# A hybrid attention and RWKV layer on eight cores: the query stage dissolved into the compression's block and the first pair of attention

## The edit

The stage `project_own` is gone. The query weights are loaded as they are during `project_tokens`, and the own tokens' high and low parts are added up there. In the compression's block eight plain fp32 products give the queries, ahead of the hidden products, and their norm and transposition are interleaved with the compression's steps; head sums and the first pair's scores move towards the block's end, and the last four units (the gate units) are loaded there. In attention, behind the first window scores, eight plain fp32 products give the gates, and ScalarE takes their tanh from PSUM. Blank lines are left out of the diff.

```diff
--- before.py
+++ after.py
@@ -455,7 +455,7 @@
 TOK_PARTS = [slice(c, c + 2) for c in (6, 4, 2, 0)]
-def project_tokens(nc, sems, A, PS, VT, U, RAW, W, own, ahead):
+def project_tokens(nc, sems, A, PS, VT, U, RAW, W, U_OWN, HALF_RT, w_own, QUERY_RAW, own_loaded, small, small_in):
@@ -464,17 +464,25 @@
     WIDTH = [TOKC if t == QT else 4 * HD for t in range(NQT)]
     with ExitStack() as ctx:
         sem = stage_semaphores(sems, "t_")
-        product, copied, tanh, hi, lo, used = (sem(n) for n in ("product", "out", "tanh", "hi", "lo", "used"))
+        product, copied, tanh, hi, lo = (sem(n) for n in ("product", "out", "tanh", "hi", "lo"))
         block = ctx.enter_context(nc.Block(no_gpsimd_drain=True))
         @block.sync
         def _(sp):
-            for u in range(ahead):
-                if u == own.early:
-                    sp.wait_ge(sems("u_toklo"), 1)
-                if u == own.early + 3:
-                    sp.wait_ge(lo, len(TOK_PARTS) - 1)
-                own.load(sp, u)
+            def load(u):
+                sp.dma_start(QUERY_RAW[u], w_own[u].rearrange("p (c n) -> p c n", c=2)).then_inc(own_loaded[u], 16)
+            load(0)
+            load(1)
+            sp.wait_ge(sems("u_toklo"), 1)
+            for place, source in small:
+                sp.dma_start(place, source).then_inc(small_in, 16)
+            sp.wait_ge(lo, len(TOK_PARTS) - 1)
+            for u in range(2, QUERY_UNITS):
+                load(u)
+            sp.wait_ge(small_in, 16 * len(small))
+            for u in range(QUERY_UNITS):
+                sp.wait_ge(own_loaded[u], 16)
         @block.tensor
         def _(pe):
@@ -494,15 +502,14 @@
                                          stop=c == final)
                     if c == final:
                         last.then_inc(product, 1)
-                if k == 1:
-                    last.then_inc(used, 1)
         @block.vector
         def _(dve):
             for k, part in enumerate(TOK_PARTS[1:]):
                 dve.wait_ge(hi, k + 1)
                 dve.tensor_tensor(W[:, 1, part], RAW[:, part], W[:, 0, part].bitcast(F32), ALU.subtract).then_inc(lo, 1)
-            own.rest(dve, 0)
+            dve.tensor_tensor(U_OWN, hi_of(U)[:, :, OWN_COLS].bitcast(F32), lo_of(U)[:, :, OWN_COLS].bitcast(F32), ALU.add)
+            dve.tensor_scalar(HALF_RT, RT[:, QT:QT + 1], 0.5, None, ALU.mult)
             for t in range(NQT):
                 dve.wait_ge(product, t + 1)
                 dve.tensor_scalar(VT[:, t, 0:WIDTH[t]], PS[:, t, 0:WIDTH[t]], RT[:, t:t + 1], None, ALU.mult).then_inc(copied, 1)
@@ -513,8 +520,6 @@
         def _(act):
             for part in TOK_PARTS[1:]:
                 act.activation(W[:, 0, part], RAW[:, part], ACT.Copy).then_inc(hi, 1)
-            act.wait_ge(used, 1)
-            own.round(act, 0)
             act.wait_ge(copied, NQT)
             act.activation(VT[:, QT, 256:TOKC], VT[:, QT, 256:TOKC], ACT.Tanh, scale=0.5).then_inc(tanh, 1)
@@ -597,111 +602,31 @@
 OWN_UNITS = 8
+QUERY_UNITS = 4
 FRONT_UNITS = 4
 GATE_BLOCKS = 2
-def project_own(nc, sems, A, PS, stream, ahead, U, NSA, Q, GATES, small, U_OWN, HALF_RT):
+def compress(nc, sems, A, WK, PS, NSA, KEYC, VC, masks_in, MASKS, w1_in, POS, W2, SUM_BY, RJ, SPREAD, spread_by, LORA, lora_in, R, Q_, U_OWN, QUERY_RAW, GATE_RAW, w_own, own_loaded):
+    BLOCKS = 2 * NCMP
+    COLS = BLOCKS + 1
+    MASKS_IN = WK.at(2304, KEYS)
+    W1 = WK.at(6144, 2, 16, CMP_HID)
+    KV = WK.at(10240, 2, 16, COLS)
+    H = WK.at(14336, 2, BLOCKS)
+    Q = WK.at(14592, 2, BLOCKS)
+    SQC = WK.at(14848, NCMP)
+    KR = WK.at(14848 + NCMP, NCMP)
+    BIAS, NEXT = WK.at(14848 + 2 * NCMP, 2), WK.at(14850 + 2 * NCMP, 1)
     RT = A.at(O_RT, NQT)[:, QT:QT + 1]
     GAINS = A.at(O_SMALL, 3)
     HEAD = A.at(O_SMALL + 24, NH)
-    SQ = Q[:, 1, :]
-    N_UNITS = OWN_UNITS
+    QUERIES, Q_SQ = Q_[:, 0, :], Q_[:, 1, :]
     heads = lambda x: x.rearrange("p (h d) -> p h d", d=HD)
-    with ExitStack() as ctx:
-        sem = stage_semaphores(sems, "q_")
-        out, squared, summed, root, inverse, normed, turned, gain, small_in = (sem(n) for n in (
-            "out", "squared", "summed", "root", "inverse", "normed", "turned", "gain", "small"))
-        block = ctx.enter_context(nc.Block(no_gpsimd_drain=True))
-        @block.sync
-        def _(sp):
-            for place, source in small:
-                sp.dma_start(place, source).then_inc(small_in, 16)
-            for u in range(ahead, N_UNITS):
-                stream.load(sp, u)
-            sp.wait_ge(small_in, 16 * len(small))
-        @block.tensor
-        def _(pe):
-            for u in range(N_UNITS):
-                g, k = divmod(u, 4)
-                if k == 0 and g >= 2:
-                    pe.wait_ge(out, g - 1)
-                stream.products(pe, u, PS[:, g % 2, :], U, 2 * k, OWN_COLS, k == 0, k == 3)
-                if u == N_UNITS - 1:
-                    pe.wait_ge(normed, 1)
-                    for j in range(PAIRS):
-                        last = pe.transpose(PS[:, 2, j * P:(j + 1) * P], Q[:, 0, j * P:(j + 1) * P], cst(A, "ident"))
-                    last.then_inc(turned, 1)
-        @block.scalar
-        def _(act):
-            def gates(g):
-                stream.wait_used(act, 4 * g + 3)
-                act.activation(GATES[:, g - 1, :], PS[:, g % 2, :], ACT.Copy, scale=RT).then_inc(out, 1)
-            for u in range(1, N_UNITS):
-                stream.round(act, u)
-                if u == 6:
-                    act.wait_ge(out, 1)
-                    act.activation(SQ, Q[:, 0, :], ACT.Square).then_inc(squared, 1)
-                if u == 7:
-                    act.wait_ge(summed, 1)
-                    act.activation(HEAD, HEAD, ACT.Sqrt, scale=1.0 / HD, bias=cst(A, "eps")).then_inc(root, 1)
-                if u % 4 == 2 and u >= 10:
-                    gates(u // 4 - 1)
-            gates(N_UNITS // 4 - 1)
-        @block.vector
-        def _(dve):
-            def queries():
-                stream.wait_used(dve, 3)
-                dve.tensor_scalar(Q[:, 0, :], PS[:, 0, :], RT, None, ALU.mult).then_inc(out, 1)
-            dve.tensor_scalar(GAINS, par(A, KG, 3), par(A, QG), HD ** -0.5, ALU.mult, ALU.mult).then_inc(gain, 1)
-            for u in range(1, N_UNITS):
-                stream.rest(dve, u)
-                if u == 2:
-                    dve.tensor_tensor(U_OWN, hi_of(U)[:, :, OWN_COLS].bitcast(F32), lo_of(U)[:, :, OWN_COLS].bitcast(F32), ALU.add)
-                    dve.tensor_scalar(HALF_RT, RT, 0.5, None, ALU.mult)
-                if u == 5:
-                    queries()
-                if u == 6:
-                    dve.wait_ge(squared, 1)
-                    dve.tensor_reduce(HEAD, heads(SQ), axis=AX.X, op=ALU.add).then_inc(summed, 1)
-                if u == 7:
-                    dve.wait_ge(root, 1)
-                    dve.reciprocal(HEAD, HEAD).then_inc(inverse, 1)
-                    dve.wait_ge(inverse, 1)
-                    dve.tensor_tensor(heads(Q[:, 0, :]), heads(Q[:, 0, :]), HEAD.unsqueeze(2).to_broadcast([P, NH, HD]),
-                                      ALU.mult).then_inc(normed, 1)
-            dve.wait_ge(gain, 1)
-            dve.wait_ge(turned, 1)
-            for kind in (CMP, SLC, WIN):
-                dve.tensor_scalar(queries_of(NSA, kind), PS[:, 2, :].rearrange("p (j n) -> p j n", n=P),
-                                  GAINS[:, kind:kind + 1], None, ALU.mult)
-def compress(nc, sems, A, WK, PS, NSA, KEYC, VC, masks_in, MASKS, w1_in, POS, W2, SUM_BY, GATES, RJ, SPREAD, spread_by, LORA, lora_in, R):
-    BLOCKS = 2 * NCMP
-    COLS = BLOCKS + 1
-    MASKS_IN = WK.at(18000, KEYS)
-    W1 = WK.at(6144, 2, 16, CMP_HID)
-    KV = WK.at(10240, 2, 16, COLS)
-    H = WK.at(16576, 2, BLOCKS)
-    Q = WK.at(17088, 2, BLOCKS)
-    SQC = WK.at(17856, NCMP)
-    KR = WK.at(17856 + NCMP, NCMP)
-    BIAS, NEXT = WK.at(17856 + 2 * NCMP, 2), WK.at(17858 + 2 * NCMP, 1)
     low, high = slice(0, 64), slice(64, 128)
     HIDDEN = PS[:, 6:8, 0:COLS]
     SQ = [WK.at(at, HALF) for at in (4096, 4608, 5120, 5632, 0, 512, 21696)] + [RJ[:, 13, HALVES[0]]]
@@ -715,6 +640,8 @@
         spread_in, lora_loaded, squared, sums, clamped, root = (
             sem(x) for x in ("spreadin", "loraloaded", "rsquared", "rsums", "rclamped", "rroot"))
         masked, empty = (sem(x) for x in ("masked", "empty"))
+        q_product, q_out, q_squared, q_summed, q_root, q_inverse, q_normed, q_turned, gain, q_ready = (sem(x) for x in (
+            "qproduct", "qout", "qsquared", "qsummed", "qroot", "qinverse", "qnormed", "qturned", "gain", "qready"))
         block = ctx.enter_context(nc.Block(no_gpsimd_drain=True))
         @block.gpsimd
@@ -728,37 +655,58 @@
             sp.dma_start(MASKS_IN, masks_in).then_inc(masks, 16)
             sp.dma_start(SPREAD, spread_by).then_inc(spread_in, 16)
             sp.dma_start(LORA, lora_in.rearrange("p (x n) -> p x n", x=2)).then_inc(lora_loaded, 16)
```

(108 more changed lines are left out.)

## The computation

```python
u = rms_norm(x, mix_norm)                 # (1024, 1024), float32
proj = u @ w_in
q, kc, vc, ks_, vs_, kw, vw, nsa_g = split(nsa part of proj)      # q: 8 heads of 64
g_a, g_b = split(gate part of proj)       # 1024 columns each

qh = rms_norm(q by head, q_gain)
k_cmp = rms_norm(compress_blocks(heads(kc), cmp_pos[0], cmp_w1[0], cmp_w2[0]), k_gain[0])
v_cmp = compress_blocks(heads(vc), cmp_pos[1], cmp_w1[1], cmp_w2[1])
# compress_blocks: gelu((63 blocks of 32 tokens + pos), flattened, @ w1) @ w2
# attention of qh over compressed, selected and window keys, summed with nsa_g as y_a
kk = kk * rsqrt(max(sum(kk * kk, per head), 1e-24))                # in the RWKV mixing, y_b
merged = sigmoid(g_a) * (y_a @ w_attn_branch) + sigmoid(g_b) * (y_b @ w_rwkv_branch)
x = x + merged @ w_out
x = x + square(relu(rms_norm(x, ffn_norm) @ w_ffn_up)) @ w_ffn_down
```

## Where the time went without the edit

| what | value |
|---|---|
| median of 3 runs | 674.19 us (667.85 to 692.24) |
| profiled execution's own time | 664.9 us |
| span of its slowest core | 662.7 us (all cores 652.6 to 662.7) |
| granted clock, mean by core | 0.950 to 0.969 |
| busy: PE, DVE, ACT | 86%, 61%, 43% of the span |
| 198 to 204.5 us: PE busy, granted clock | 5.17 of 6.50 us, 1.00 |
| 204.5 to 218 us | 12.20 of 13.50 us, 1.00 |
| 218 to 226 us | 4.70 of 8.00 us, 0.66 |
| 226 to 231 us | 5.00 of 5.00 us, 0.86 |
| 231 to 239 us | 8.00 of 8.00 us, 1.00 |
| 239 to 252 us | 5.45 of 13.00 us, 0.71 |
| 252 to 290 us | 33.69 of 38.00 us, 0.92 |

### One profiled run, no edit

One profiled execution on the slowest core, in us unless ns is written; L12 is line 12 of the kernel. 1 busy time (PEld: TensorE's weight loads), 2 busy tenths in 40 slices (PEclk: granted clock), 3 DMA queues, 4 the chain that ended last, 5 costly groups with the idle time before them and its releaser, 6 DMA issues. The chain is left out here.

```text
span 662.7 us, 16151 instructions; the slowest of 8 cores (652.6 to 662.7 us)
## 1 busy us (share of the span) xinstructions
PE 570.7 (86%) x6994; PEld 450.3 (68%) x6994; DVE 401.3 (61%) x649; ACT 287.7 (43%) x441; POOL 131.8 (20%) x106
## 2 busy tenths in 40 slices
PE   3999999999898768977787888787887678999996
PEld 2878788888796355662466777676654456778885
DVE  3861337927418746867664556555424497899994
ACT  5721201011215535654534444444213565878782
POOL 0031211314300010215365454353000000000000
PEclk9999999999999787999879988998899898999999
DMA  8522121112462523000310102011042598699970
GB/s 236 187 63 64 32 53 44 52 44 63 119 206 62 160 88 123 2 1 1 106 57 3 37 4 94 8 66 36 4 160 72 175 303 295 213 317 341 327 260 33
DMA packets 21701, 74.77 MB, mean 113 GB/s; under 512 B 2560, under 2 KB 3456, under 8 KB 21248
## 3 DMA queue, kind: packets, MB, share of 16 engines
q1 hardware_dynamic: 21488, 73.71, 34.8%
q10 hardware_dynamic: 144, 0.04, 0.0%
HBM read 73.21 MB, written 0.52 MB: 111 GB/s over the span
## 5 line engine op out<-in xcount | busy, mean ns | idle before, releaser
L339 PE MATMUL psum<-u,split 128*128 128x512 f32 (+1 forms) x248 | 93.5, 377 | 13.5 <-DVE u L394 10.7
L576 DVE TENSOR_TENSOR last_split<-kept,last_split 128x1024 fp32r<-128x1024 f32 x80 | 93.3, 1219 | 4.0 <-ACT last_split L571 4.0
L340 PE MATMUL psum<-u,split 128*128 128x512 f32 (+1 forms) x248 | 92.3, 372 | 0.0
L341 PE MATMUL psum<-u,split 128*128 128x512 f32 (+1 forms) x248 | 92.2, 372 | 0.0
L571 ACT ACTIVATE last_split<-kept 128x1024 fp32r<-128x1024 f32 x80 | 78.4, 1051 | 0.0
L285 ACT ACTIVATE split<-raw 128x1024 fp32r<-128x1024 f32 x16 | 17.0, 1061 | 117.3 <-PE psum L341 110.9
L269 POOL TENSOR_TENSOR split<-raw,split 128x1024 fp32r<-128x1024 f32 x16 | 40.3, 2523 | 132.5 <-ACT split L285 132.5
L339 PEld LDWEIGHTS psum<-u,split 128*128 128x128 f32 x248 | 47.4, 191 | 23.5 <-DVE u L394 10.7
L583 PE MATMUL psum<-last_split,own_split 128*128 128x512 f32 x144 | 58.7, 408 | 5.1 <-DVE own_split L2208 2.2
L585 PE MATMUL psum<-last_split,own_split 128*128 128x512 f32 x144 | 57.2, 397 | 0.0
L584 PE MATMUL psum<-last_split,own_split 128*128 128x512 f32 x144 | 57.1, 396 | 0.0
(11 more groups left out here) (307 smaller groups left out, 1162.5 us busy)
## 6 DMA issues: line engine op xcount, KB each, us to landing
kept<-w_last SPq DMA_DIRECT2D x80, 512.0 KB, 7.2
raw<-w_first SPq DMA_DIRECT2D x16, 512.0 KB, 4.0
kept<-w_own SPq DMA_DIRECT2D x11, 512.0 KB, 5.7
tiles_rk<-x SPq DMA_DIRECT2D x8, 512.0 KB, 12.1
raw<-w_own SPq DMA_DIRECT2D x4, 512.0 KB, 8.6
kept<-w SPq DMA_DIRECT2D x2, 1024.0 KB, 8.5
attn_tiles<-w_tok SPq DMA_DIRECT2D x1, 1120.0 KB, 9.3
tiles_rk<-w_own SPq DMA_DIRECT2D x2, 512.0 KB, 6.1
```

Source lines behind the costliest of these rows:

```text
L339: pe.matmul(out, W[:, s, 0, c, :], hi_of(U)[:, c, cols], start=c == 0, stop=False)
L340: pe.matmul(out, W[:, s, 0, c, :], lo_of(U)[:, c, cols], start=False, stop=False)
L341: last = pe.matmul(out, W[:, s, 1, c, :], hi_of(U)[:, c, cols], start=False, stop=c == KC - 1)
L576: dve.tensor_tensor(W[:, 1], self.raw[self.raw_slot(u)[0]], W[:, 0].bitcast(F32), ALU.subtract).then_inc(self.split, 1)
```

## Timing with the edit

Faster: a run takes 0.9% less time than it did.

The changed kernel takes 0.991 of the time of the kernel before (95% interval 0.9882 to 0.9938): 6 us less. The median of its 20 runs is 667.93 us (658.55 to 694.15) beside 668.89 us of 20 runs before; these two medians hold executions that some other state of the chip had lengthened, which the ratio leaves out. Its profiled execution took 659.81 us, with a span of 657.8 us on the slowest core.

A forecast was written before the change was run, and what follows sets the result against it. No engine was taken as full: a chain of short steps between TensorE, VectorE and ScalarE plus two block borders bounds the stretch. 12.5 us less, 4 lost: 674.19 becomes 665.7, put at 664 for a lower profiled execution; range 654 to 672.

The forecast's parts named there:

- the likeliest case: Whole kernel: 664 us, within 2% of before, chance 0.73; faster by over 2% had 0.22.
- the stretch from the token projection's end to attention's first drain: Query stage and compression's block together: about 29 us instead of 41.5, so 12.5 us less.
- the query products: Compression's block: eight plain fp32 products of 512 columns at 1.8 ns a column, about 7 us.
- The merged block: Queries within the compression's block, from weight issue at 204.8 to table load and border at 233: about 29 us.
- the wait for the compression weights: Compression's block: weights land 8.5 us after issue, about 213.5; query products fit in front, hidden products run to 221.
- The steps behind them: After the hidden products: transposes, head sums, GELU, small products, key norm to about 228, last sums and scores to 232.
- Attention's first pair: Eight gate products behind the first window scores: 7 us, of which 4 us remain on the path.
- 2 of idle time: Attention's first pair: 2 us of the gate products fall where TensorE idled from 251.0 to 253.0.
- 1 for the clock: Attention's first pair: about 1 us won back by a clock that rises earlier.
- Later stages only shift: Stages after attention's first pair: they only shift, so the net of about 8.5 us less stays.
- The slow side that was named: Gate products at slow clock (14 us, 11 net), weights delayed by added loads (4 us or more): about 677 us; slower 0.05.
- the sum of 8.5 us: Whole kernel: 12.5 us less in both blocks, 4 us lost in attention, net about 8.5 us less.

## Looking back

### Why the prediction was right in direction, and where its steps missed

The prediction was 664 us (654 to 672), the likeliest case a gain of 8.5 us, within 2% of the kernel before. Measured were 667.93 us and a ratio of 0.991, a gain of 6 us. Direction and range held, and the time stayed within 2% of before. That 664 came within 4 us of the measured time is in part luck: it was reckoned down from 674.19 us, the median of three executions, where twenty gave 668.89, and the gain itself is a sum in which misses of both signs offset one another, as told below.

**The main cause.** The gain is the stretch from the token projection's end to attention's first drain, 40.0 us before and 26.2 changed by the median of the cores: 13.8 us, for 12.5 forecast. Attention gives back 3.6 of it (45.3 instead of 41.7 us), the RWKV stage about 2 (230.1 instead of 227.8, and 230.7 instead of 228.7 in a second pair of profiles). What makes the stretch short is where the products stand; their plain fp32 form alone gives nothing: with plain fp32 products, in a query stage kept as it was, the stretch stayed at 40.1 us and the kernel at 0.998 (0.995 to 1.001) of the time before. With the head sums alone put back at the front of TensorE's order it was 32.7 us, so 6.4 of the 13.8 us hang on that order: the query products can start at once and fill the time in which the weights land, the keys are copied into place and ScalarE squares, and the head sums fill the waits of the GELU and the key norm. For most of the other 7.4 us there is a plain source: the eight gate products have left the stretch for attention. With plain products in the old stage all sixteen took 14.0 us, and the gates' eight are half of them, so about 7 us (an estimate from that run). The rest of the merging (the queries' norm hidden in the block, one border less, a clock that does not fall) was not taken apart, and the shares need not simply add. Nor was the new block run with rounded products, so the plain form may still be what allows the move.

**The merged block was put at 29 us and took 26.3.** The arithmetic was right, with 1.8 ns a column for plain fp32: the query products took 7.1 us for the forecast 7. Mis-sized was the wait for the compression weights. The forecast let the hidden products, the compression's first, begin 8.7 us behind the weights' issue, when both pieces had landed. But they need the first piece first, and over the cores it landed 5.1 to 6.8 us behind its issue in the changed kernel (4.8 to 7.0 before), the second 7.2 to 10.0 (7.0 to 10.4 before). So the hidden products followed the query products without a pause, 7.0 us behind the issue. It was not that the weights had become faster. The steps behind them, by hand put at 11 us from the hidden products' end to the end of the scores, took 10.1.

**The granted clock was left out of that sum.** The kernel before ran this stretch at 0.90 to 0.97 and took 38.9 to 41.8 us over the cores; the changed one, in its first profile, ran it at 1.00 on every core, in 26.2 or 26.3 us. A wait of 3.3 us for ScalarE's first square is gone, after which the first twelve records of head sums took 8.3 us on the slowest core of the kernel before:

```profile
221.61 8.27 PE L774 MATMUL psum<-kept,tiles_rk 128*96 128x512 f32 x12 [3.30 <-ACT kept L800]
```

At the higher level, 2.4 GHz, the same twelve records take 5.4 us. The term is small, though: on four of the eight cores of the kernel before the sums ran at the higher level in spite of the same wait, and these cores still took 38.9 to 39.5 us. By these cores the clock is worth at most 3 us of a core's gain and about 1 at the median. In the words of the Trainium skill, TensorE: Matmul & The Clock Gate (Part 1: The HAM clock gate), the default state is throttled and activity releases the throttle; these rows agree as far as they go, as they show the lower level, 1.2 GHz, behind a wait, on four cores of eight, and the higher in a stretch without such a wait.

**Attention's first pair was forecast at 4 us lost and lost 3.6.** The forecast was 7 us of products, less 2 of idle time, less 1 for the clock. Each term showed, two of them mis-sized in opposite directions: 8.1 us of products, less 2.0 us in which TensorE had idled, less 1.8 us because the next scores ran at full clock (1.99 us instead of 3.79), which is 4.3. With the gate products left out, the idle time and the slow scores came back and the drains took 40.9 us, 4.4 less. That is also 0.8 less than the 41.7 of the kernel before, which nothing here explains. The mechanism of this step held.

**"Later stages only shift" failed.** Gains and losses up to attention sum to 10.2 us by the median of the cores; 6 arrived. Two losses stand behind it, and they need not add up exactly.

The first is the RWKV stage, whose code is the same: it took 2 us more in both pairs of profiles, and 9.3 more on the core that was slowest in both kernels of the first pair. In it a TensorE gap of 1.4 to 2.2 us that waits for nothing stands 85 to 87 us behind attention in the first profile of the changed kernel, where the kernel before has none. When 16 matmul records were put back ahead of the stage (32 records with their weight loads), no gap over 1 us stood at that place any more, and as in the kernel before one of 1.0 to 1.6 us stood 78 to 81 us behind attention on more than half of the cores, so the gap's place goes by the instruction stream. Yet the stage's length did not come back with it (230.1 us), and the sum of such gaps is nearly the same in all kernels. That the stage became longer is measured; by what, stays open. Part of it may be scatter, since single cores lie between 223.8 and 237.3 us.

The second is the granted clock of single pairs of cores. Of the eleven executions of the changed kernel that the ratio compares, five had one or two pairs of neighbouring cores whose mean granted clock was 0.92 to 0.93, and the slowest core was one of these each time. These five took 666.0 to 668.1 us (mean 666.9); the six others took 658.6 to 662.3 (mean 660.2), which is 8.7 us below the 668.9 of the kernel before (mean of the 16 compared). In a second profile of the changed kernel such a pair can be seen: the clock fell to 0.81 some 5 us into the stretch, with TensorE busy without a pause, and stayed there, but for drops to the lower level, until 370 us. In 23 executions of the kernel before, again without those that the ratio leaves out, no pair is below 0.937, and there is none with plain products in the old stage (10 executions), with the head sums first (9) or with one-column products put ahead of the query products (4), which all ran the stretch below 1.00; without the gate products, where it ran at 1.00, it came in one of 4. Whether the fuller stretch brings it about was not tested and is not shown.

So the sum of 8.5 us came close to what the kernel gains where no pair of cores has a lower clock, 8.7 us, because a block better by 1.3 us than forecast stood against a later stage longer by 2.

The slow side that was named, gate products at the slow clock and weights delayed by the added loads, did not come: the products took 8.1 us and not 14, and the added loads, which are queued behind the weights, did not hold them up.

### What to carry to other kernels

Before a simpler form of some arithmetic is credited with a gain, price it in its old place: here the simpler form alone gave nothing, and the stretch lost 14 us when half of the products moved into a chain of short dependent steps and half to a later stage, which paid 3.6 of it back. In such a block, put first on the busiest engine what needs no other engine's result, and keep work without a deadline for the waits at its end; here TensorE's clock was then 1.00 over the stretch. And do not book a gain that stops in the middle of the kernel at full value: a later stage of many small matmuls, and a lower clock on a few cores, can return some of it when the slowest core decides. So look at all cores and more than one profile, for a transfer's time too: its scatter over the cores was larger than the difference first read off one of them.

### What the hardware showed beyond expectation

- Sixteen records of one-column products, 1.8 us at the head of a block, were followed on core 0 by a granted clock of 0.56 in the next 3 us, and the query products behind them took 8.8 us instead of 7.1. In the changed kernel, where 512-column products stand first, it was 1.00 in the same place.
- TensorE stands still for 17 to 24 us on most cores of the RWKV stage in gaps of 0.6 to 3.8 us for which the profile shows no wait, and a shift of the stream by 16 matmul records and their weight loads moves one of them. The Trainium skill, Runtime: NRT & Kernel Launch (Instruction fetch mechanics), describes an instruction buffer filled in blocks whose boundary costs are mostly hidden. A gap that moves with the stream's place fits such blocks; that it is instruction fetch no trace here shows, and if it is, it is not hidden in this stage.
- TensorE's granted clock can stand between its two levels while the engine is busy: 0.81 on cores 0 and 1, and on no other, in most of the 160 us from 209.6 us on in one profile of the changed kernel. These two cores took 664.2 and 659.6 us, the other six 649.5 to 655.8. The kernel's time is that of its slowest core, so one such pair sets it.
